# Delta net: ScalarE's place for the middle tap of the query's convolution, around scan step 6

## The edit

On ScalarE the tap of the query moves from before `oa(6)` and `vn(6)` to behind them. No instruction is added or taken away, and the other engines' programs are the same. Of head 0, which has no scan beside it, the order is unchanged.

```diff
                 if h:
                     take_pair(h, "u2q")
                 nc.scalar.activation(warm, const(m, C_EPS, 1), ACT.Silu)
-                tap("q")
                 oa(6)
                 vn(6)
+                tap("q")
                 by_half = uq.rearrange("p (t s n) -> p t s n", t=4, s=2)
                 act.wait_ge(dve_step, VE.after(h, "right_q"))
```

## What the kernel has to compute

```python
def _gated_deltanet(hl, hc, w_qkv, conv_w, w_gate, ...):
    u = jax.nn.silu(_dwconv(h @ w_qkv, conv_w))          # three taps per channel
    q, k, v = jnp.split(u, 3, axis=-1)
    q, k, v = _l2norm(heads(q)), _l2norm(heads(k)), heads(v).astype(F32)
    ...

def _chunk_gated_delta(q, k, v, g, beta, state0):
    ...
    def step(S, inp):
        q_i, k_i, u_i, w_i, g_i, a_i = inp
        v_new = u_i - jnp.einsum('bhcd,bhde->bhce', w_i, S)
        o = (jnp.einsum('bhcd,bhde->bhce', q_i * jnp.exp(g_i)[..., None], S)
             + jnp.einsum('bhij,bhje->bhie', a_i, v_new))
        g_last = g_i[..., -1]
        S = (S * jnp.exp(g_last)[..., None, None]
             + jnp.einsum('bhcd,bhce->bhde', k_i * jnp.exp(g_last[..., None] - g_i)[..., None], v_new))
        return S, o
```

## Where the time went without the edit

| | before |
|---|---|
| time, median of 3 runs | 2516.91 us (2515.23 to 2519.57) |
| the profiled execution: its own time, its span | 2521.11 us, 2519.0 us |
| TensorE matmul busy (weight load) | 96% (63%) of the span |
| VectorE, ScalarE, GpSimd busy | 41%, 29%, 22% |
| granted clock, mean | 0.983 |
| granted clock in the 6 us around tx6 of the seven heads with both parts | 1.00, 1.00, 0.72, 1.00, 0.72, 1.00, 0.72 |

### One profiled run, no edit

One profiled execution on the slowest core, in us unless ns is written; L12 is line 12 of the kernel. 1 busy time (PEld: TensorE's weight loads), 2 busy tenths in 40 slices (PEclk: granted clock), 3 DMA queues, 4 the chain that ended last, 5 costly groups with the idle time before them and its releaser, 6 DMA issues. The chain is left out here.

```text
span 2519.0 us, 38259 instructions
## 1 busy us (share of the span) xinstructions
PE 2429.5 (96%) x14497; PEld 1577.8 (63%) x14498; DVE 1033.4 (41%) x2376; ACT 738.4 (29%) x1634; POOL 554.3 (22%) x505
## 2 busy tenths in 40 slices
PE   7999999998999999999899999999989999999998
PEld 4555555555555555555577877887654459477494
DVE  2454455417676675210655555665341110110100
ACT  3354445312122221011545544554221110010110
POOL 0211111013232232332443344442100100000000
PEclk8999999999999999999999999999989999999999
DMA  8224322312333334120210110112149998685931
GB/s 268 74 74 117 103 73 74 112 41 83 116 111 115 115 102 119 53 62 15 78 35 27 27 33 20 35 35 66 45 149 353 343 337 278 208 267 149 296 106 30
DMA packets 323354, 298.89 MB, mean 119 GB/s; under 512 B 5953, under 2 KB 285633, under 8 KB 323105
## 3 DMA queue, kind: packets, MB, share of 16 engines
q1 hardware_dynamic: 318880, 281.58, 36.7%
q0 software_dynamic: 4352, 15.60, 2.6%
HBM read 281.95 MB, written 13.63 MB: 117 GB/s over the span
## 5 line engine op out<-in xcount | busy, mean ns | idle before, releaser
L1394 PE MATMUL bank<-hidden,weight_ring 128*128 128x384 f32 x704 | 236.0, 489 | 5.4 <-ACT hidden L451 5.4
L688 PE MATMUL bank<-weight_ring,hidden 128*128 128x384 f32 x672 | 238.0, 498 | 1.6 <-ACT work L866 1.3
L1543 DVE SCALAR_TENSOR_TENSOR weight_ring<-weight_ring,silu_c 128x256 f32<-128x256 f32 x308 | 213.0, 732 | 5.5
L1394 PEld LDWEIGHTS bank<-hidden,weight_ring 128*128 128x128 f32 x704 | 132.8, 191 | 97.8 <-issue 11.0
L1394 PE MATMUL bank<-weight_ring 128*128 128x384 f32 x528 | 181.6, 494 | 0.3 <-DVE work L1551 0.3
L688 PEld LDWEIGHTS bank<-weight_ring,hidden 128*128 128x128 f32 x672 | 122.0, 191 | 92.6 <-issue 16.3
L1926 PE MATMUL bank<-work,weight_ring 128*128 128x224 f32 x768 | 147.7, 354 | 0.0
L2695 PE MATMUL bank<-work 64*64 64x64 f32 x3840 | 141.1, 222 | 5.1 <-DVE work L3482 2.3
L1926 PEld LDWEIGHTS bank<-work,weight_ring 128*128 128x128 f32 x768 | 144.1, 190 | 1.9 <-ACT work L2001 1.6
L1394 PEld LDWEIGHTS bank<-weight_ring 128*128 128x128 f32 x528 | 99.4, 192 | 70.0 <-issue 5.9
L2695 PEld LDWEIGHTS bank<-work 64*64 64x64 f32 x3840 | 128.6, 135 | 20.7 <-issue 12.6
(11 more groups left out here) (459 smaller groups left out, 4192.7 us busy)
## 6 DMA issues: line engine op xcount, KB each, us to landing
weight_ring<-in_moe_w_in SPq DMA_DIRECT2D x64, 1024.0 KB, 10.5
weight_ring<-in_ada_w SPq DMA_DIRECT2D x38, 1024.0 KB, 5.3
weight_ring<-in_ffn_w_in SPq DMA_DIRECT2D x44, 512.0 KB, 5.0
hidden<-in_moe_w_out SPq DMA_DIRECT2D x8, 2816.0 KB, 11.8
residual<-in_moe_w_out SPq DMA_DIRECT2D x8, 2816.0 KB, 16.4
work<-in_moe_w_in SPq DMA_DIRECT2D x16, 1024.0 KB, 10.7
weight_ring<-in_na_w_qkv SPq DMA_DIRECT2D x24, 512.0 KB, 9.6
weight_ring<-in_gdn_w_qkv SPq DMA_DIRECT2D x24, 512.0 KB, 4.1
```

Source lines behind the costliest of these rows:

```text
L688: mm = nc.tensor.matmul(m.psum[6][:, 0:3 * P], m.H[:, k, t * P:(t + 1) * P], weights(u)[:, k, :], start=(k == 0), stop=(k == KD - 1))
L1394: mm = nc.tensor.matmul(bank[:, 0:HT], w[:, k, :], t[:, k, :], start=(first and k == 0), stop=(last and k == HK - 1), skip_group_check=True)
L1543: nc.vector.scalar_tensor_tensor(out=out, in0=ada_slab[:, k, :], scalar=by, in1=out, op0=ALU.mult, op1=ALU.add).then_inc(acc_ok, 1)
```

## On the chip

The edit hardly moved the run time (+0.36%).

| | before | after |
|---|---|---|
| time, median | 2517.55 us (2515.23 to 2520.32, 7 runs) | 2526.56 us (2525.66 to 2528.20, 7 runs) |
| ratio | | 1.0036, 95% interval 1.0024 to 1.0048 |
| the profiled execution: its own time, its span | 2521.11 us, 2519.0 us | 2525.66 us, 2523.7 us |
| TensorE's wait ahead of tx6, seven heads | 12.2 us | none |
| TensorE's wait ahead of the products of ks7, seven heads | none (its weight load stands idle 0.31 us in four heads) | 20.2 us |

The change costs 9.0 us. The two profiled executions lie only 4.7 us apart in span, because that of before was itself 3.6 us over its median: it reaches the first query product 1.8 us later than that of after, and spends 1.8 us in waits behind ks7 of head 7 that the other does not have. So what follows goes by distances inside a head, not by the two spans.

What follows compares the result with a forecast made beforehand. The prediction took VectorE's way through the tap to st6 and ks7 to set the time in four heads; +4.9 us delay and +2.6 us clock gave +7.5 us, 2524.5 us, range 2517.5 to 2529.5.

Steps and rivals of the forecast that it cites:

- The old wait goes: Before tx6 at scan step 6, heads 1 to 7: TensorE's idle 1.75 us a head, 12.2 us in all, goes.
- It does not come off the time: At ks7: it needs st6, which VectorE makes after the tap; TensorE's wait moves there and grows to about 2.5 us.
- The delay of a head: Query tap behind `vn(6)` in seven heads: tap and ks7 about 0.7 us later each, +4.9 us.
- The clock: TensorE's three falls behind the old wait go, about 5 us; four or five return behind ks7, 1.5 x 1.7 = +2.6 us.
- The strongest way to end not slower: No clock fall after the new wait at ks7: 4.9 us of delay meet 5.1 us won back, 2517 us.

## Afterwards

### Why the prediction was right, and what in it was off

The kernel takes 9.0 us longer (2517.55 to 2526.56 us, ratio 1.0036, interval 1.0024 to 1.0048). The main cause: behind v_new the query's middle tap starts 0.53 us later after the query's sum, and VectorE's new state of scan step 6, which in its program follows the taps, U and a transpose, comes 0.78 us later; the product ks7 that needs this state comes 0.79 us later in seven heads, 5.5 us. The rest is the tensor engine's clock, which falls in five heads instead of three in the profiled executions, at 1.48 us each, 3.0 us. Together 8.5 of 9.0 us; the 0.5 left lie within the interval. By the times of the two kernels with their waits filled by idle products, told below, the split is 4.9 and 4.2 us.

**The old wait goes.** The prediction said that the update product tx6 would start right behind the last query product and that its wait of 1.75 us, 12.2 us in seven heads, would go. It did: tx6 starts 0.87 us after the last query product begins, with no wait.

**It does not come off the time.** The prediction said that ks7 depends on the tap by way of VectorE's program, and that the wait would move there and grow. It did: 20.2 us ahead of ks7, 2.88 in each head, where 2.5 were forecast. One reading on this way was wrong: the prediction took four waits for VectorE's state at this line, 1.0 us in all, for ks7's. They stand between 1797 and 1832 us, in the scan of the last head, which has no taps beside it. What the trace has for ks7 before the change is its weight load, which stands idle 0.31 us in the four heads without a fall of the clock, put down to no engine. That the way through the tap set the time there, and that it is the cause of the delay, is shown by two runs. With only the query part of o taken ahead of the tap, and v_new left behind it, tx6 starts as early, ks7 stands where it stood (6.18 us after the last query product begins, 6.97 with the change) and waits for VectorE's state there, and the kernel takes 2513.63 us. With ScalarE in the changed order, but the new state moved ahead of the left tap and the next x ahead of U on VectorE, the wait before ks7 is gone and the kernel takes 2514.12 us; heads without a fall of the clock are 72.28 us apart there, against 73.29 with the change.

**The delay of a head.** The prediction put it at 0.7 us, all from the tap's place. It is 0.79, of another make: 0.53 from the tap (the forecast had tx6 1.03 us behind the start of the last query product and v_new 0.5 us behind tx6, and they come 0.87 and 0.42 behind) and 0.25 from the right tap, which takes 1.24 us instead of 0.98. The forecast moved VectorE's instructions in time and left their durations as they were. The profile shows what has changed around the right tap. Before, it started while GpSimd had 0.44 us left of scaling the decay matrices (L3241, the second of which ends at 1379.57 in head 2); now it starts later against GpSimd's program and finds 0.69 us left of the first mask (L3214, from 1377.69 to 1379.00). The tap grew by the same 0.25 us. In all 84 left and right taps of the query in the six traces the tap takes 0.75 us plus what GpSimd has left of its instruction beyond 0.20 us when the tap starts, to within 0.02 us. The Trainium skill, "GPSIMD Engine Reference", section "Specifications", says that GpSimd shares its memory interfaces with VectorE and contends with VectorE's instructions that have two inputs in SBUF. The right tap is such an instruction, and the trace agrees with its 0.98 and 1.24 us. No run changed GpSimd's work by itself.

**The clock.** The prediction had the three falls of the old wait go, and four or five come behind ks7, at 1.7 us each, +2.6 us. Five came in the profiled execution, at 1.48 us each (heads 74.77 us apart with one, 73.29 without), so two more than before: +3.0 us. The count was right, and the price was too high by 0.2 us: it took the loss of clock in the 6 us window whole, 1.7 us. Where the 0.2 us are made good was not traced. Two runs price them: with ten idle products put into the wait of the changed kernel no head shows a fall, and it takes 2518.71 us, 7.9 less; with seven put into the wait of the kernel before it takes 2513.77 us, 3.7 less. Without any falls the change still costs 4.9 us, and the falls come to 7.9 - 3.7 = 4.2 us by these times, against the 3.0 counted in the profiled executions. The Trainium skill, "TensorE: Matmul & The Clock Gate", section "HAM oscillation — how this bites in real kernels", says that a wait can bring the engine to the low clock, so that the work behind it starts slowly; the trace agrees, with a mean granted clock of 0.72 in the 6 us behind the wait and 1.00 there when it is filled.

**The sum.** 7 x 0.7 + 1.5 x 1.7 = 7.5 us was forecast, 2524.5; the terms measure 7 x 0.79 + 2 x 1.48 = 8.5, and the time was 2526.56, inside 2517.5 to 2529.5. The strongest way to end not slower, no fall behind the new wait, did not come about; the changed kernel with its wait filled shows what it would have given, 2518.7 instead of the 2517 named.

### What to carry to other kernels

An instruction that is moved behind others on one engine is paid for by whoever waits for it on the others: follow it through their programs to the next product, and ask which of the two ways is the later one there. Here the two instructions that were moved ahead together had opposite worth: the query part of o cost the tap nothing, and v_new cost it 0.53 us; taking the first alone ahead is the better half (2513.63 us). A wait moved on the tensor engine should be priced with its clock: one long wait can cost more than much the same wait in two parts (1.75 us in one piece came with three falls, 1.44 and 0.21 us with none).

### What the runs showed of the hardware that was not expected

- How often the clock fell went with the length of a single wait of TensorE in these profiled executions: 0 of 7 heads behind 1.44 us (with 0.21 us some 3.5 us earlier), 3 of 7 behind 1.75, 2 of 7 behind 1.77 (the new state moved ahead of the left tap), 5 of 7 behind 2.88. Within one kernel the seven waits are of one length, so whether a given wait makes it fall is not settled by its length alone.
- Products that nobody uses paid for themselves: 10 of them in seven heads, 2.39 us each time, took 7.9 us off the changed kernel, as they stood in a wait that was there in any case.
- How long a query tap of 128x511 elements takes goes by what GpSimd has left of its instruction when the tap starts: with 0.18 us left it takes 0.75 us, with 0.44 us 0.98, with 0.69 us 1.24, with 0.73 us (the left tap behind the new state) 1.28, each nearly the same in all seven heads. It holds the other way too: in head 2 a mask of GpSimd that starts beside a running tap takes 1.31 us, one that meets none 0.86.
